# A hybrid attention encoder: the f16 high parts of the transposed latent queries written by ScalarE, the low parts by VectorE

## The chip, the cores and the metric
The kernel runs on one core of a Trainium2 chip. A core has TensorE for matrix products and transposes, VectorE, ScalarE and GpSimd for elementwise work, and SyncE, which here issues all transfers. Each has its own queue and works it off in order; they meet at semaphores. The metric is the device time in microseconds (us) of one execution. Products write to PSUM, which has 8 banks; everything else lies in SBUF.

## The reference, cut to what matters
Two layers run over two sequences, one of 512 tokens and one of 1024, with shared weights. Group A of a layer is latent attention: the queries come from a low-rank latent, get a rotary part, and meet the keys of 8 heads; group B is grouped-query attention with 8 query heads.

```python
def mixer_layer(x, c, t, row, col, ...):
    h = rms_norm(x, g_norm) * (1 + scale[:, None, :]) + shift[:, None, :]
    proj = h @ w_in            # q_lat, kv_lat, k_rope, z_a, q_b, k_b, v_b, z_b
    qa = (rms_norm(q_lat, g_qa) @ w_uq).reshape(B, S, MLA_HEADS, MLA_QK_DIM).transpose(0, 2, 1, 3)
    qa = jnp.concatenate([qa[..., :MLA_NOPE_DIM], rotate(qa[..., MLA_NOPE_DIM:], t)], axis=-1)
    ...
    oa = block_attention(qa[:, :, None], ka, va, MLA_SCALE)
    ya = heads_to_tokens(oa) * jax.nn.silu(z_a)
    ...
    ob = block_attention(qb, kb, vb, GQA_SCALE)
    yb = heads_to_tokens(ob) * jax.nn.silu(z_b)
    out = jnp.concatenate([ya, yb], axis=-1) @ w_out
    return x + gate[:, None, :] * out
```

## The kernel before, in words
Four phases follow each other: layer 0 and layer 1, each first for the sequence of 512 tokens (a short phase, 4 tiles of 128 tokens) and then for that of 1024 (a long phase, 8 tiles). In the code `q` is the phase, `l` the layer, `r` is 1 in a long phase. A phase begins with key steps, which make keys and values of all tiles. The last key step also prepares the queries of tile 0 (`DRAIN_ROUNDS`, lines 82 to 86); it is called the drain here. Then come the tiles.

A tile has 16 slots, one for each head: heads 0 to 7 are of group A, 8 to 15 of group B. In slot h TensorE multiplies the scores of head h + 2 (`scores`, L739), turns the probabilities of head h (`turn`, transposes, L721) and mixes the values of a head before (`mix`, L972). VectorE reduces the scores to their maximum (`row_max`, L1374, and L1377 for its scale). ScalarE takes the exponential (L1620). In f32 a probability is carried as two f16 numbers: ScalarE writes the high part from PSUM (L1632), and VectorE subtracts it and writes the low part (`move_pt`, L1390). In the long phases the even heads' probabilities are turned by DMA instead: ScalarE copies them to f16 (L1626), VectorE makes the low part (L1397), and SyncE issues the turn (L664).

Between these stand side products, which the tables `FINISH`, `GATE_A`, `OWN`, `PREPARE` (lines 65 to 72) put into slots, the same for every engine: out0 and out1 are the output product of the tile before (slots 11 to 14, not in the first tile of a phase), z_a and z_b the gates, y_a^T and y_b^T the transposes of the attention's result. `PREPARE` makes the queries of the next tile, so it is absent in the last tile of a phase. Its last two, q_a^T0 behind the head work of slot 12 and q_a^T1 behind that of slot 14, transpose the latent queries of heads 0 to 3 and 4 to 7 into PSUM, 96 rows by 4 x 128 columns. `query_out` (L1312) takes them out: `split` (L1255) has VectorE write `high = f16(ps * scale)` (L1257), wait for it, and write `low = f16(ps * scale - high)` (L1258), both into `QTa`. There are 48 such pairs: 8 in the four drains, 12 in tiles of the short phases, 28 in tiles of the long ones. The next tile's first scores (heads 0 to 3 of it, in slots 14 and on) need q_a^T0 out of PSUM, which VectorE tells by `mm_free`.

ScalarE, in a slot, first does what the heads need (L1632 and L1620), then its share of the slot's side products (its `side`, until now only the tanh of the gates, `gate_tanh`, L1601), and last, in the short phases, a high part of the input weights (L1566), in slots 4, 6, ... 14 of the third tile and 0, 2, ... 14 of the fourth (`W_SPLIT_SLOTS`, line 61). The keys in the key steps are already written as the change writes the queries: high by ScalarE (L1531), low by VectorE (L1291).

In the first short phase three further side products per tile make the modulation of layer 1 (`ada0` to `ada2`, L749 and L1037).

Of the kernel before, what the change touches and what calls it, by code (L numbers as in the profile page):

```python
# [22 lines left out]
ACT = mybir.ActivationFunctionType  # L23
# [11 lines left out]
QK = NOPE + ROPE  # L35
# [84 lines left out]
def encoder(nc, x_prompt, x_sample, c_prompt, c_sample, w_ada, b_ada, g_norm, w_in, g_qa, w_uq,  # L120
# [21 lines left out]
    with ExitStack() as ctx:  # L142
# [175 lines left out]
        def turn_bank(S, h, c):  # L318
# [6 lines left out]
            "wuq_ready", "wukv_ready", "wout_ready",  # L325
            "x_loaded0", "x_loaded1", "h_stored0", "h_stored1", "h_loaded", "x_rstd", "x_squared", "xn_ready", "mm_ready", "mm_free",
            "kv_row_ready", "kv_squared", "kv_hat", "k_rope_ready", "k_dup_ready", "k_high",
            "ql_squared", "ql_hat", "qb_squared", "qb_ready", "qa_ready", "z_tanh",
            "p_high", "p_low", "p_turned", "scores_ready", "max_ready", "exp_done", "tr_ready", "pt_high", "pt_low", "pv_done",
            "weights1_loaded", "weights1_top", "maxima_local", "maxima_ready", "gains_ready",  # L330
            "w_top_local", "w_top_ready", "in_scales", "w_high", "w_low", "w_stored0", "w_stored1", "w_parts_loaded",
# [687 lines left out]
        def _(dve):  # L1019
# [114 lines left out]
            for q, (l, r) in enumerate(inst):  # L1134
# [177 lines left out]
                def query_out(name, i, ps):  # L1312
# [14 lines left out]
                    elif name == "q_lat^T":  # L1327
                        last = nc.vector.tensor_copy(qlT, blocks[:, 0:2, :])
                    elif name in ("q_up0", "q_up1"):
                        last = nc.vector.tensor_scalar(q_row[:, 4 * c:4 * c + 4, :],  # L1330
                                                       ps[:, 0:4 * QK].rearrange("p (h d) -> p h d", h=4),
                                                       MLA_SCALE, None, ALU.mult)
                    elif name in ("q_a^T0", "q_a^T1"):
                        last = split(QTa[0:QK, 0, 4 * c:4 * c + 4, :], QTa[0:QK, 1, 4 * c:4 * c + 4, :], blocks[0:QK],
                                     q_scale[0:QK, l:l + 1])
                    elif name in ("q_b^T0", "q_b^T1"):
                        last = nc.vector.tensor_copy(QTb[:, 4 * c:4 * c + 4, :], blocks)
                    elif name in ("y_a^T", "y_b^T"):
                        a = int(name == "y_b^T")
                        if r:  # L1340
                            high, low = (yT_parts[:, part, 4 * a:4 * a + 4, :] for part in (0, 1))
                            then(nc.vector.tensor_copy(high, blocks))
                            last = nc.vector.tensor_tensor(low, blocks, high, ALU.subtract)  # L1343
                        else:
                            last = nc.vector.tensor_copy(yT[:, 4 * a:4 * a + 4, :], blocks)
                    else:
                        if c == 0:
                            dve.wait_ge(s["out_loaded"], 16 * (b0 + i + 1))
                        half = x_out[:, c * BANK:(c + 1) * BANK]
                        if r:  # L1350
                            last = nc.vector.scalar_tensor_tensor(out=half, in0=ps, scalar=y_unscale[:, i % 2:i % 2 + 1], in1=half,
                                                                  op0=ALU.mult, op1=ALU.add)
                        else:
                            last = nc.vector.tensor_tensor(half, ps, half, ALU.add)
# [131 lines left out]
        def _(act):  # L1486
# [21 lines left out]
            for q, (l, r) in enumerate(inst):  # L1508
# [87 lines left out]
                def gate_tanh(name, n, bank):  # L1596
                    if name in ("z_a", "z_b"):
                        a = int(name == "z_b")
                        act.wait_ge(s["mm_ready"], n)
                        half = in_unscale[:, l, 1:2] if r else 0.5  # L1600
                        nc.scalar.activation(G[:, a * MIX:(a + 1) * MIX], psum[:, bank, :], ACT.Tanh, scale=half) \  # L1601
                            .then_inc(s["z_tanh"], 1)

                def final_square(i):
                    act.wait_ge(s["mm_free"], at["out1"])
# [331 lines left out]
```

## Time and profile before
| | us |
|---|---|
| median of 3 runs | 2233.83 |
| lowest, highest | 2233.15, 2234.62 |
| the profiled execution | 2229.66 |
| its span, first to last instruction | 2227.6 |
| TensorE busy | 1984.4 |
| VectorE busy | 1588.0 |
| ScalarE busy | 1027.2 |
| GpSimd busy | 845.7 |

The profile is of one execution, so what is counted in it is set against 2229.66. A timeline row gives the start and the length in us, the engine, the line of the kernel, the operation with what it writes and reads, how many instructions the row merges, and in square brackets how long the engine was idle before it and which instruction ended that.

### The profile page before, as it was taken

What the parts mean: (1) busy time and instruction counts of PE and PEld (TensorE: products, weight loads), DVE (VectorE), ACT (ScalarE), POOL (GpSimd) and SP (SyncE); (2) the same over time, 40 slices, a digit from 0 to 9 for tenths busy, and PEclk for the clock granted to TensorE, in tenths of its full rate; (3) what the DMA queues carried; (4) which work ended last, traced back from release to release, by engine and by line L of the source; (5) the groups of instructions that cost most, each with busy time, mean ns of one, the idle gap of its engine ahead of it and who ended that gap; (6) DMA issues with size and microseconds to landing.
All of it is one profiled execution on the core that took longest, in us unless ns stands there. A gap on an engine that the chain in (4) does not pass through costs nothing.

```text
span 2227.6 us, 40522 instructions
## 1 busy us (share of the span) xinstructions
PE 1984.4 (89%) x15994; PEld 1179.1 (53%) x15994; DVE 1588.0 (71%) x2634; ACT 1027.2 (46%) x2110; POOL 845.7 (38%) x1343
## 2 busy tenths in 40 slices
PE   4888998998799999999898899879878999999987
PEld 1445554454556565656554555445445565556554
DVE  4668766596877777777755776648678777777774
ACT  1224345344555555555522434525365555555553
POOL 0663240395522233133145533119742332233220
PEclk8999999999999999999999999989999999999998
DMA  9812134561534343443481001346144334443443
GB/s 326 321 48 74 60 105 163 193 224 35 131 77 84 81 80 77 86 86 67 89 321 61 13 34 50 123 169 252 55 115 97 84 77 88 94 86 77 86 86 86
DMA packets 344752, 248.48 MB, mean 112 GB/s; under 512 B 273418, under 2 KB 299120, under 8 KB 344564
## 3 DMA queue, kind: packets, MB, share of 16 engines
q1 hardware_dynamic: 344566, 245.91, 40.3%
q8 instruction: 128, 2.10, 0.4%
q14 instruction: 58, 0.48, 0.1%
HBM read 130.50 MB, written 39.88 MB: 76 GB/s over the span
## 4 chain that ended last, share of the span: by engine, by line
PE 56%; DVE 21%; DMA 13%; ACT 5%; issue 3%; SPq 2%; POOL 1%; DVEq 0%; ACTq 0%; POOLq 0%
PE psum L739 28%; DMA region<-hT 10%; PE psum L730 6%; PE psum L732 6%; PE psum L731 6%; PE psum L721 5%; PE psum L972 5%; DVE nmax L1374 3%; DVE hT L1397 2%; DVE hT L1080 2%; DVE region L1390 2%; DMA hT<-h_transposed 2%; ACT hT L1626 1%; DVE region L1325 1%; ACT region L1601 1%
## 5 line engine op out<-in xcount | busy, mean ns | idle before, releaser
L1374 DVE TENSOR_REDUCE nmax<-psum 128x1 f32<-128x1024 f32 (+1 forms) x384 | 398.6, 1038 | 20.7 <-PE psum L739 19.0
L721 PE MATMUL psum<-ident,region 128*128 128x128 f32 (+2 forms) x2200 | 314.4, 282 | 64.3 <-ACT region L1620 18.7
L721 PEld LDWEIGHTS psum<-ident,region 128*128 128x128 f32 (+2 forms) x2200 | 248.8, 142 | 117.0 <-issue 57.1
L1632 ACT ACTIVATE PT_next<-psum 128x512 f16<-128x512 f32 x256 | 140.4, 593 | 310.5 <-PE psum L721 310.2
L739 PE MATMUL psum<-KTa,region 96*128 96x512 f16 x960 | 247.1, 390 | 20.8 <-DVE region L1258 13.4
L1689 POOL TENSOR_TENSOR region<-region,rope_sb 128x64 f32<-128x64 f32 (+3 forms) x384 | 163.0, 445 | 269.2 <-DVE region L1330 259.2
L739 PE MATMUL psum<-Wq,hT 128*128 128x512 f32 (+1 forms) x512 | 202.6, 542 | 0.0
L730 PE MATMUL psum<-Wq,hT 128*128 128x512 f16 (+1 forms) x512 | 181.7, 355 | 16.0 <-DVE region L1343 9.0
L1390 DVE TENSOR_TENSOR PT_next<-psum,PT_next 128x512 f16<-128x512 f32 x256 | 164.3, 683 | 38.7 <-ACT PT_next L1632 38.5
L739 PE MATMUL psum<-KTb,region 128*128 128x512 f16 x640 | 171.6, 383 | 18.2 <-ACT xn L1620 12.8
L1397 DVE TENSOR_TENSOR hT<-xn,hT 128x1024 f16<-128x1024 f32 x112 | 148.7, 1327 | 46.7 <-ACT hT L1626 45.8
L732 PE MATMUL psum<-Wq,hT 128*128 128x512 f16 (+1 forms) x512 | 181.1, 354 | 0.0
L731 PE MATMUL psum<-Wq,hT 128*128 128x512 f16 (+1 forms) x512 | 181.1, 354 | 0.0
L1493 ACT ACTIVATE junk<-region 128x64 bf16<-128x64 f32 (+3 forms) x300 | 87.2, 294 | 193.5 <-DVE region L1276 124.7
L1620 ACT ACTIVATE region<-psum,nmax,scalars 128x1024 f32<-128x1024 f32 (+1 forms) x128 | 126.2, 986 | 107.3 <-DVE nmax L1377 105.7
L1620 ACT ACTIVATE region<-psum,nmax,unscale 128x1024 f32<-128x1024 f32 (+1 forms) x128 | 125.6, 982 | 104.0 <-DVE nmax L1377 103.8
L1626 ACT ACTIVATE hT<-xn 128x1024 f16<-128x1024 f32 x112 | 118.4, 1057 | 108.4 <-DMA region<-hT 107.5
L1689 POOL TENSOR_TENSOR scalars<-scalars 128x1 f32<-128x1 f32 x32 | 6.5, 226 | 423.7 <-ACT region L1620 423.7
L739 PEld LDWEIGHTS psum<-KTa,region 96*128 96x128 f16 x960 | 92.7, 100 | 125.3 <-issue 28.6
L739 PE MATMUL psum<-region,hT 128*128 128x416 f32 x384 | 144.3, 530 | 12.7 <-DVE Vb L1258 8.6
L739 PEld LDWEIGHTS psum<-Wq,hT 128*128 128x128 f32 x512 | 93.6, 190 | 75.3 <-issue 71.7
L1325 DVE SCALAR_TENSOR_TENSOR region<-region,psum 128x512 f32<-128x512 f32 x48 | 33.0, 688 | 136.9 <-ACT region L1601 136.9
(202 smaller groups left out, 3890.8 us busy)
## 6 DMA issues: line engine op xcount, KB each, us to landing
w_in_parts<-parts SPq DMA_DIRECT2D x28, 512.0 KB, 2.8
Wq<-w_in_parts SPq DMA_DIRECT2D x16, 896.0 KB, 7.0
Wq<-in_w_in SPq DMA_DIRECT2D x6, 2048.0 KB, 14.9
hT<-h_transposed SPq DMA_DIRECT2D x24, 512.0 KB, 4.3
Va<-in_w_ada SPq DMA_DIRECT2D x12, 1024.0 KB, 5.4
Wout<-in_w_out SPq DMA_DIRECT2D x4, 2048.0 KB, 10.5
h_transposed<-parts SPq DMA_DIRECT2D x16, 512.0 KB, 2.9
Wout<-in_w_out SPq DMA_DIRECT2D x16, 512.0 KB, 4.8
```

Of the source, the lines that this page charges most:

```text
L721: return nc.tensor.transpose(out, in_, ident[0:n, 0:n])
L730: nc.tensor.matmul(out, rows[:, 0, k, :], high(k), start=k == 0, stop=False)
L731: nc.tensor.matmul(out, rows[:, 0, k, :], low(k), start=False, stop=False)
L732: last = nc.tensor.matmul(out, rows[:, 1, k, :], high(k), start=False, stop=k == KD - 1)
L739: last = nc.tensor.matmul(out, lhsTs[k], rhss[k], start=k == 0, stop=k == n - 1)
L1374: last = nc.vector.reduce_max(nmax[:, h:h + 1], scores_buf(h, S), AX_X, negate=True)
L1390: nc.vector.tensor_tensor(pt(h, S, 1, 4 * c)[:, 0:4, :], psum[:, turn_bank(S, h, c), :].rearrange("p (c n) -> p c n", c=4), pt(h, S, 0, 4 ...
L1397: nc.vector.tensor_tensor(p_rows[:, S:2 * S], probs_buf(h, S, i == NT - 1), p_rows[:, 0:S], ALU.subtract).then_inc(s["p_low"], 1)
L1620: nc.scalar.activation(probs_buf(h, S, i == NT - 1), scores_buf(h, S), ACT.Exp, bias=nmax[:, h:h + 1], scale=scale, accum_out=sums[:, h:h ...
L1626: nc.scalar.activation(p_rows[:, 0:S], probs_buf(h, S, i == NT - 1), ACT.Copy).then_inc(s["p_high"], 1)
L1632: nc.scalar.activation(pt(h, S, 0, 4 * c)[:, 0:4, :], psum[:, turn_bank(S, h, c), :].rearrange("p (c n) -> p c n", c=4), ACT.Copy).then_in ...
L1689: mul = lambda out, a, b: nc.gpsimd.tensor_tensor(out, a, b, ALU.mult)
```

## The change
For q_a^T0 and q_a^T1 ScalarE writes the high part, with a scale that it reads from memory, as soon as the transposes are in PSUM (`mm_ready`). It says so by a new semaphore, `qa_high`. VectorE waits for that and writes the low part alone. On ScalarE the copy stands in `gate_tanh`, so it comes where the slot's side products come, ahead of the weights' high part.

```diff
@@ -1331,8 +1331,10 @@
                     elif name in ("q_a^T0", "q_a^T1"):
-                        last = split(QTa[0:QK, 0, 4 * c:4 * c + 4, :], QTa[0:QK, 1, 4 * c:4 * c + 4, :], blocks[0:QK],
-                                     q_scale[0:QK, l:l + 1])
+                        dve.wait_ge(s["qa_high"], 2 * (b0 + i) + c + 1)
+                        last = nc.vector.scalar_tensor_tensor(out=QTa[0:QK, 1, 4 * c:4 * c + 4, :], in0=blocks[0:QK],
+                                                              scalar=q_scale[0:QK, l:l + 1], in1=QTa[0:QK, 0, 4 * c:4 * c + 4, :],
+                                                              op0=ALU.mult, op1=ALU.subtract)
@@ -1600,6 +1602,11 @@
                         nc.scalar.activation(G[:, a * MIX:(a + 1) * MIX], psum[:, bank, :], ACT.Tanh, scale=half) \
                             .then_inc(s["z_tanh"], 1)
+                    if name in ("q_a^T0", "q_a^T1"):
+                        c = 4 * int(name[-1])
+                        act.wait_ge(s["mm_ready"], n)
+                        nc.scalar.activation(QTa[0:QK, 0, c:c + 4, :], psum[0:QK, bank, :].rearrange("p (h n) -> p h n", h=4),
+                                             ACT.Copy, scale=q_scale[0:QK, l:l + 1]).then_inc(s["qa_high"], 1)
```

Nothing moves on TensorE, GpSimd and SyncE. Lines behind the edits shift: VectorE's L1374 becomes L1376, ScalarE's L1620 becomes L1627. In the rows below `region` holds the queries and, under the same name, the probabilities and gates.

VectorE in the drain of the first phase, before, from the evacuation of q_up0 and q_up1 (L1330) to the first maxima:

```order
L1330 TENSOR_SCALAR region<-psum 128x384 x2
L1325 SCALAR_TENSOR_TENSOR region<-region,psum 128x512
L1257 TENSOR_SCALAR region<-psum,scalars 96x512
L1258 SCALAR_TENSOR_TENSOR region<-psum,scalars,region 96x512
L1257 TENSOR_SCALAR region<-psum,scalars 96x512
L1258 SCALAR_TENSOR_TENSOR region<-psum,scalars,region 96x512
L1374 TENSOR_REDUCE nmax<-psum 128x1
```

and now:

```order
L1330 TENSOR_SCALAR region<-psum 128x384 x2
L1325 SCALAR_TENSOR_TENSOR region<-region,psum 128x512
L1335 SCALAR_TENSOR_TENSOR region<-psum,scalars,region 96x512 x2
L1376 TENSOR_REDUCE nmax<-psum 128x1
L1379 TENSOR_SCALAR nmax<-nmax,scalars 128x1
```

The two high parts are gone from between the gate (L1325) and the first maximum.

ScalarE in the third tile of the first phase, slots 12 to 15, before: exponentials (L1620), high parts of turned probabilities (L1632) and of the weights (L1566):

```order
L1632 ACTIVATE region<-psum 128x512
L1566 ACTIVATE parts<-Wq,in_scale 128x2x512
L1620 ACTIVATE region,sums<-psum,nmax,unscale 128x512
L1632 ACTIVATE region<-psum 128x512
L1620 ACTIVATE region,sums<-psum,nmax,unscale 128x512
L1632 ACTIVATE region<-psum 128x512
L1566 ACTIVATE parts<-Wq,in_scale 128x2x512
L1620 ACTIVATE region,sums<-psum,nmax,scalars 128x512
```

and now, with L1627, L1639 and L1568 for the same lines:

```order
L1639 ACTIVATE region<-psum 128x512
L1608 ACTIVATE region<-psum,scalars 96x512
L1568 ACTIVATE parts<-Wq,in_scale 128x2x512
L1627 ACTIVATE region,sums<-psum,nmax,unscale 128x512
L1639 ACTIVATE region<-psum 128x512
L1627 ACTIVATE region,sums<-psum,nmax,unscale 128x512
L1639 ACTIVATE region<-psum 128x512
L1608 ACTIVATE region<-psum,scalars 96x512
L1568 ACTIVATE parts<-Wq,in_scale 128x2x512
L1627 ACTIVATE region,sums<-psum,nmax,scalars 128x512
```

The copies of the queries (L1608) stand ahead of the weights' high part and of the exponential of the next slot.

## Rows read from the trace of the kernel before
**Rows 1.** The page, part 1 (busy us, share of span, instructions) and part 4:

```profile
PE 1984.4 (89%) x15994; PEld 1179.1 (53%) x15994; DVE 1588.0 (71%) x2634; ACT 1027.2 (46%) x2110; POOL 845.7 (38%) x1343
...
PE 56%; DVE 21%; DMA 13%; ACT 5%; issue 3%; SPq 2%; POOL 1%; DVEq 0%; ACTq 0%; POOLq 0%
```

**Rows 2.** Groups by line and shape (busy us, mean ns | idle before); a timeline row, ScalarE:

```profile
L1257 DVE TENSOR_SCALAR region<-psum,scalars 96x512 f16<-96x512 f32 x48 | 35.6, 742 | 25.8 <-PE psum L721 25.8
...
L1531 ACT ACTIVATE KTa<-psum,scalars 96x512 f16<-96x512 f32 x48 | 30.4, 676 | 32.0 <-PE psum L721 31.4
...
510.82 1.26 ACT L1531 ACTIVATE KTa<-psum,scalars 96x512 f16<-96x512 f32 x2 [2.84 <-PE psum L721]
```

**Rows 3.** Timeline of VectorE, drain of the first phase:

```profile
122.28 0.69 DVE L1325 SCALAR_TENSOR_TENSOR region<-region,psum 128x512 f32<-128x512 f32 x1 [7.02 <-ACT region L1601]
122.89 0.74 DVE L1257 TENSOR_SCALAR region<-psum,scalars 96x512 f16<-96x512 f32 x1
123.67 0.75 DVE L1258 SCALAR_TENSOR_TENSOR region<-psum,scalars,region 96x512 f16<-96x512 f32 x1
124.33 0.74 DVE L1257 TENSOR_SCALAR region<-psum,scalars 96x512 f16<-96x512 f32 x1
...
125.77 0.68 DVE L1374 TENSOR_REDUCE nmax<-psum 128x1 f32<-128x512 f32 x1
```

**Rows 4.** Timeline of ScalarE, the same drain:

```profile
121.58 0.60 ACT L1601 ACTIVATE region<-psum 128x512 f32<-128x512 f32 x1 [9.77 <-PE psum L739]
126.73 0.78 ACT L1620 ACTIVATE region<-psum,nmax,scalars 128x512 f32<-128x512 f32 x1 [4.56 <-DVE nmax L1377]
```

**Rows 5.** Timeline of TensorE, the same drain:

```profile
124.47 1.47 PE L739 MATMUL psum<-KTa,region 96*128 96x512 f16 x6 [2.06 <-DVE region L1258]
127.66 1.12 PE L721 MATMUL psum<-ident,region 128*128 128x128 f32 x4 [1.72 <-ACT region L1620]
```

**Rows 6.** Timeline of VectorE, drain of the second phase:

```profile
523.86 1.23 DVE L1374 TENSOR_REDUCE nmax<-psum 128x1 f32<-128x1024 f32 x1 [0.20 <-PE psum L739]
```

**Rows 7.** Timeline of TensorE, first tile of the third phase:

```profile
1248.73 1.05 PE L721 MATMUL psum<-ident,region 128*96 128x128 f32 x8
...
1251.44 0.81 PE L739 MATMUL psum<-KTa,region 96*128 96x512 f16 x3 [0.40 <-DVE region L1258]
...
1257.19 0.52 PE L972 MATMUL psum<-Vb,region 128*128 128x64 f16 x12 [0.42 <-DVE region L1390]
```

**Rows 8.** Timeline of TensorE, second tile of the third phase:

```profile
1329.78 0.52 PE L972 MATMUL psum<-Vb,region 128*128 128x64 f16 x12 [0.88 <-DVE region L1390]
```

**Rows 9.** Timelines, third tiles of the first and third phase:

```profile
326.50 1.14 ACT L1566 ACTIVATE parts<-Wq,in_scale 128x1024 f16<-128x1024 f32 x1
331.07 0.78 ACT L1620 ACTIVATE region<-psum,nmax,scalars 128x512 f32<-128x512 f32 x1 [3.43 <-DVE nmax L1377]
...
330.25 1.06 PE L721 MATMUL psum<-ident,region 128*96 128x128 f32 x8
...
332.14 1.07 PE L721 MATMUL psum<-ident,region 128*128 128x128 f32 x8
...
1401.13 0.52 PE L972 MATMUL psum<-Vb,region 128*128 128x64 f16 x12 [0.72 <-DVE region L1390]
```

**Rows 10.** Timelines, slot 14 of a tile of the second phase:

```profile
895.52 1.49 PE L721 MATMUL psum<-ident,region 128*96 128x128 f32 x12
...
898.94 1.47 PE L739 MATMUL psum<-KTa,region 96*128 96x512 f16 x6 [0.19 <-ACT xn L1620]
...
896.18 0.75 DVE L1257 TENSOR_SCALAR region<-psum,scalars 96x512 f16<-96x512 f32 x1 [1.10 <-PE psum L721]
...
896.62 1.09 ACT L1632 ACTIVATE PT_next<-psum 128x512 f16<-128x512 f32 x2 [5.13 <-PE psum L721]
```

**Rows 11.** Timeline of TensorE, first tile of the fourth phase:

```profile
1683.38 0.87 PE L972 MATMUL psum<-Vb,region 128*128 128x64 f16 x24 [0.34 <-DMA region<-hT]
```

**Rows 12.** Stretches (busy us and instructions per engine, PEclk, DMA share, GB/s), drain of phase 1:

```profile
125.00:130.00 5.00, 3.28 (x25) 1.32 (x23) 2.44 (x6) 2.31 (x5) 4.07 (x5) 0.61 0.01 2
130.00:135.00 5.00, 4.53 (x35) 2.48 (x28) 4.18 (x8) 1.35 (x3) 0.00 (x0) 0.71 0.59 198
```

More of the change, by code:

```diff
@@ L327, in encoder @@
             "kv_row_ready", "kv_squared", "kv_hat", "k_rope_ready", "k_dup_ready", "k_high",
-            "ql_squared", "ql_hat", "qb_squared", "qb_ready", "qa_ready", "z_tanh",
+            "ql_squared", "ql_hat", "qb_squared", "qb_ready", "qa_ready", "qa_high", "z_tanh",
             "p_high", "p_low", "p_turned", "scores_ready", "max_ready", "exp_done", "tr_ready", "pt_high", "pt_low", "pv_done",
```

## The prediction
> **What bounds the kernel now.** I read the page's busy shares and the chain that ended last first [rows 1]: TensorE is busy for 89% of the span and has 56% of the chain, VectorE 71% and 21%, ScalarE 46% and 5%. So the change takes work off the second engine and gives it to one with much room. But shares don't say where TensorE waits for VectorE, nor where it waits for ScalarE. So I went through the timelines around all 48 writes of a high part. They lie in four kinds of place: 8 in the last key step of the four phases (the drain), 12 in tiles of the two short phases (512 tokens), 28 in tiles of the two long ones (1024 tokens).
>
> **What the edit itself costs.** VectorE loses 48 multiplies of 742 ns [rows 2]; a pair of writes runs 0.78 us apart [rows 3]. ScalarE gains 48 copies. The nearest row is its own write of the high parts of the keys, the same 96x512 from PSUM with a scale from memory: 676 ns [rows 2]. Two in a row take 1.26 us [rows 2], so one holds the queue for 1.26 - 0.68 = 0.58 us; I use 0.59. The sum of busy time falls by 48 x (742 - 676) ns = 3 us, which decides nothing: VectorE's low part now waits for ScalarE's high part.
> The two rows put ScalarE ahead, 676 ns against 742. The Trainium skill (ScalarE: Activation LUTs, Rules for kernel authors) says to use VectorE and not ScalarE for a multiply, as VectorE can be up to about 3 times faster per element; by that rule this change would lose time, by the rows it costs ScalarE less than it saves VectorE. The rule's case is rival D.
>
> **The drains.** Here ScalarE is idle. In the first phase VectorE ends the gate product at 122.97, then writes high, low, high, low and reduces the first row of scores right behind, at 125.77 [rows 3]. ScalarE has ended the gate's tanh at 122.18 and does nothing until 126.73 [rows 4]; TensorE waits 2.06 us for the first low part and 1.72 us for the first exponential [rows 5]. After the change ScalarE writes both high parts from about 122.1 to 123.3, behind the tanh. VectorE then writes both low parts from 122.89 to about 124.3. TensorE starts the scores 0.78 us earlier, at 123.69. Its six matmuls last 1.47 us, the first head's three some 0.8, so they are done at 124.5. The reduction starts at 124.55 instead of 125.77: 1.2 us earlier. The third phase shows the same rows. **Short drains: 2 x 1.2 = 2.4 us.**
> In the long drains VectorE waits for the scores before it reduces [rows 6], so only the earlier start of the scores counts: **2 x 0.77 = 1.5 us.** What is late next is the exponential's own chain, and it moves as a whole.
>
> **First tiles of the short phases.** No output product runs there, so VectorE sets the pace. TensorE waits for the low part of q_a^T0 and, in the third phase, for the low probabilities of head 15 [rows 7]. ScalarE must now place a copy between exponentials. In the third phase q_a^T0 is in PSUM at about 1249.3 (four of the eight transposes begun at 1248.73), when exponential 14 is ready too, so that one starts 0.6 us later. VectorE's low part starts behind the copy, at 1250.08. Before, it started at 1250.55 (TensorE's 1251.44, less 0.75 and the 0.14 us between a low part's end and TensorE's start). So 0.47 us of gain is left. At q_a^T1 the exponential that follows would have waited for VectorE anyway; there the gain grows to 0.93 us, at the product that starts behind the wait for head 15. In the first phase exponential 14 isn't ready before the copy ends, and I get one pitch, 0.78 us. **Together 1.7 us.**
>
> **Second tiles of the short phases.** TensorE is fed by the 3.7 us output products, and VectorE's saving is idle time, with one exception: in the third phase TensorE waits 0.88 us for the low probabilities of head 15 [rows 8]. That wait shortens by 0.73 us, ScalarE being late by only 0.35 us there. **0.7 us.**
>
> **Third tiles of the short phases.** Here the new wait has something queued behind it. In slots 12 and 14 ScalarE also writes a high part of the input weights (L1566), and the new copy stands ahead of it. Before, that ran at 326.50, while TensorE multiplied; exponential 0 started at 331.07, as soon as its maximum was there [rows 9]. Now ScalarE sits at its wait until q_a^T1 is in PSUM (about 330.8, four of the eight transposes begun at 330.25), copies until 331.5, writes the weights until 332.6, and starts the exponential at about 332.48: 1.4 us late. Behind it TensorE turns the probabilities of head 0, which it began at about 332.65 (the second four from 332.14) and will begin at about 333.35. **A loss of 0.7 us in the first phase.** In the third phase TensorE also waits 0.72 us later on for the low part of head 15 [rows 9], which doesn't move, so the loss is swallowed. In slot 12 a 3.7 us product covers the same delay. If that cover were gone, it would be 1.4 us at each of four places.
>
> **Long tiles.** Of the 14 with writes, 12 look alike [rows 10]. VectorE waits for the transposes of q_a^T1 and writes high at 896.18 and, one pitch later, low at 896.96. ScalarE is idle until the first turned block at 896.62. After the change ScalarE copies from about 896.17 and is free at 896.76. VectorE's low part starts between 896.87 and 896.96. So VectorE gains nothing that anyone waits for, and ScalarE's blocks and exponential 0 come 0.14 us late (bounds: 0, if it starts a little sooner, and 0.59, a full copy). TensorE waits for exactly this exponential, 0.19 us, before the scores of head 2 [rows 10], in all 12 tiles. The waits that follow in the tile hang on TensorE itself, so nothing swallows it. **A loss of 12 x 0.14 = 1.7 us.** q_a^T0, two slots earlier, delays exponential 14 as much, but an output product of 2.6 us covers that. In the first tiles of the long phases VectorE gains 0.78 us, but in the fourth phase TensorE then waits for a DMA [rows 11]; I put them at 0 to 0.3 us each, and take nothing.
>
> **The sum.** Gains 2.4 + 1.5 + 1.7 + 0.7 = 6.3 us; losses 0.7 + 1.7 = 2.4 us; net 3.9 us. The profiled execution took 2229.66 us, with a span of 2227.6, and would take 2225.8. The median of the runs shown is 4.2 us above it, so I subtract from that: 2233.8 - 3.9 = **2229.9 us**, 0.17% faster. About 0.2%, or 4.5 us, is what a measurement of this kernel can tell from no change.
>
> **Rivals.**
> (A) *The clock gives more back.* After the waits of a short drain TensorE's granted clock is 0.61 and then 0.71 for ten microseconds [rows 12]; its two levels are 1.2 and 2.4 GHz, and before the fall it had idled 2.06 us, then 1.72. With the first wait down to 1.3 us the fall may come later or not at all. It costs 3.28 x 0.39 + 4.53 x 0.29 = 2.6 us per short drain. With two of them gone, or two and a like amount in the long phases: 5 to 10 us more, some of it hidden, so 2220 to 2226, point 2224. For it: the wait is nearly halved. Against: the second wait, for the exponential, keeps its length.
> (B) *The drains' gain is lost.* The first tiles of the long phases run in part on DMAs (probabilities turned by DMA, output weights stored and fetched), and a wait there may take what the drain gave. Then the sum is 6.3 - 3.9 - 2.4 = 0: 2233.8. Against it: those DMAs are started by the engines that move earlier.
> (C) *ScalarE's queue becomes the bound, the other side.* If the copy is passed on whole before exponential 0 in the 12 long tiles (0.59 instead of 0.14: 7.1 us), and the third tiles of the short phases lose 1.4 us at two places, the losses are 9.9 us against 6.3: 2237.4. With the gains of the drains halved as well, 2239.3. It decides from a copy that starts at 896.3 or later, or a delay above 0.4 us. Against it: ScalarE shows 3 to 5 us of idle time ahead of these copies, and only the transposes hold them.
> (D) *ScalarE takes three times VectorE's 742 ns for a copy*, 2.2 us. It would then be free 1.7 us late instead of 0.14 in each of the 12 long tiles, 21 us of loss, and the time about 2250. The 48 writes of L1531 leave it 1 in 100. This is what the Trainium skill's rule above would make of it.
> (E) *The change doesn't do what it says*: the new waits are those of one high part per low part, so it does; no chance of its own.
>
> **How the numbers follow.** The main case has 0.53: 0.20 of it below 2229.4 (faster by over 0.2%), 0.33 above. A has 0.19, all faster. B has 0.18, all within 0.2%. C has 0.09 and D 0.01, 0.08 of the two slower. That gives faster 0.39, within 0.2% 0.53, slower 0.08. The range goes from 2225, which takes in the better half of the main case and the near part of A, to 2235, which takes in B and the near part of C; some 2 in 10 lie outside, mostly below.
>
> **What would show it.** 48 copies of about 676 ns on ScalarE, and none of the 742 ns writes on VectorE. In the short drains TensorE's wait falls from 2.06 to about 1.3 us, and the first exponential starts 3.9 us behind the tanh's start instead of 5.15. In the long tiles the 0.19 us wait grows to about 0.33. The weight write in slot 14 of the third tile of the first phase starts behind the q_a^T1 copy. The first tile of the third phase is some 0.9 us shorter. I am wrong if the long tiles gain, if the clock after the drains stays at full, or if exponential 0 is late by half a microsecond.

## The result, and the profile after

| | before | changed |
|---|---|---|
| median, us (runs) | 2233.49 (4) | 2218.48 (4) |
| lowest, highest | 2231.52, 2234.62 | 2213.86, 2220.39 |
| the profiled execution | 2229.66 | 2220.39 |
| its span | 2227.6 | 2218.3 |

The ratio is 0.9931, with a 95% interval of 0.9913 to 0.9949: the change makes the kernel 0.7% faster, 15 us by these medians. In two later comparisons it was 0.9941 (0.9926 to 0.9956) and 0.9954 (0.994 to 0.9968). I had predicted 2229.9 us in a range of 2225 to 2235; the time lies below the range. So the question is where three to four times the predicted gain came from. The two profiled executions lie only 9.3 us apart: one tile of the second phase, for one, took 59.96 us before and 62.08 in the changed kernel. What is counted in these two adds up to 9.3 us and not to 15.

The page of the changed kernel, parts 1 and 4, against [rows 1]:

```profile
PE 1981.5 (89%) x15994; PEld 1179.7 (53%) x15994; DVE 1554.5 (70%) x2586; ACT 1054.1 (48%) x2158; POOL 844.1 (38%) x1343
...
PE 59%; DVE 19%; DMA 12%; ACT 5%; issue 3%; SPq 1%; POOL 1%; DVEq 0%; ACTq 0%; POOLq 0%
```

VectorE lost 33.5 us of work, ScalarE gained 26.9. The groups of the two instructions that write a query part now, by line and shape, against [rows 2]:

```profile
L1335 DVE SCALAR_TENSOR_TENSOR region<-psum,scalars,region 96x512 f16<-96x512 f32 x48 | 35.4, 744 | 47.7 <-ACT region L1608 47.4
...
L1608 ACT ACTIVATE region<-psum,scalars 96x512 f16<-96x512 f32 x48 | 32.3, 682 | 141.4 <-PE psum L721 141.4
```

The copy takes 682 ns (676 was the estimate). All of ScalarE's idle time in front of the copies, 141.4 us, ends with TensorE's transposes; nothing else held them up while ScalarE was free.

The drain of the first phase, timelines of all three engines, against [rows 3 to 5]:

```profile
121.89 0.60 ACT L1603 ACTIVATE region<-psum 128x512 f32<-128x512 f32 x1 [10.28 <-PE psum L739]
122.39 1.25 ACT L1608 ACTIVATE region<-psum,scalars 96x512 f16<-96x512 f32 x2
122.60 0.69 DVE L1325 SCALAR_TENSOR_TENSOR region<-region,psum 128x512 f32<-128x512 f32 x1 [7.02 <-ACT region L1603]
123.20 1.40 DVE L1335 SCALAR_TENSOR_TENSOR region<-psum,scalars,region 96x512 f16<-96x512 f32 x2
124.00 1.47 PE L739 MATMUL psum<-KTa,region 96*128 96x512 f16 x6 [1.27 <-DVE region L1335]
124.94 0.69 DVE L1376 TENSOR_REDUCE nmax<-psum 128x1 f32<-128x512 f32 x1 [0.33 <-PE psum L739]
125.91 0.78 ACT L1627 ACTIVATE region<-psum,nmax,scalars 128x512 f32<-128x512 f32 x1 [2.27 <-DVE nmax L1379]
126.83 1.06 PE L721 MATMUL psum<-ident,region 128*128 128x128 f32 x4 [1.36 <-ACT region L1627]
```

The copies start beside VectorE's gate product and have ended 0.44 us after VectorE begins its first low part. TensorE's first wait falls from 2.06 to 1.27 us, and the exponential starts 4.0 us behind the tanh instead of 5.15. This is as the prediction has it.

To see where the rest came from I set the times of VectorE's gate products (L1325) against each other. There are two per tile, with nothing of the change in them. The table has the time from the gate product of a drain (z_a) to the next one (z_b, in tile 0), in the profiled execution of each kernel:

| us | phase 1 | phase 2 | phase 3 | phase 4 |
|---|---|---|---|---|
| before | 25.57 | 31.98 | 23.20 | 32.95 |
| changed | 24.37 | 30.56 | 22.06 | 26.56 |
| predicted shift | -1.2 | -0.77 | -1.2 | -0.77 |
| found | -1.20 | -1.42 | -1.14 | -6.39 |

The short drains are right to a tenth. The fourth phase holds the surprise: 6.4 us where I had 0.8. Its rows, kernel before, VectorE, TensorE and GpSimd:

```profile
1594.92 0.69 DVE L1325 SCALAR_TENSOR_TENSOR region<-region,psum 128x512 f32<-128x512 f32 x1 [5.42 <-ACT region L1601]
1597.19 4.44 PE L739 MATMUL psum<-KTa,region 96*128 96x512 f16 x12 [2.23 <-DVE region L1258]
1599.93 1.22 DVE L1374 TENSOR_REDUCE nmax<-psum 128x1 f32<-128x1024 f32 x1 [1.45 <-PE psum L739]
1603.49 15.83 POOL L1689 TENSOR_TENSOR Wout<-Wout,region 128x1024 f32<-128x1024 f32 x6
1603.86 3.07 DVE L1397 TENSOR_TENSOR hT<-xn,hT 128x1024 f16<-128x1024 f32 x1 [0.71 <-ACT hT L1626]
1612.39 2.43 DVE L1397 TENSOR_TENSOR hT<-xn,hT 128x1024 f16<-128x1024 f32 x1 [1.51 <-ACT hT L1626]
1627.87 0.69 DVE L1325 SCALAR_TENSOR_TENSOR region<-region,psum 128x512 f32<-128x512 f32 x1 [1.91 <-ACT region L1601]
```

and of the changed kernel:

```profile
1592.17 0.69 DVE L1325 SCALAR_TENSOR_TENSOR region<-region,psum 128x512 f32<-128x512 f32 x1 [5.42 <-ACT region L1603]
1593.66 2.75 PE L739 MATMUL psum<-KTa,region 96*128 96x512 f16 x12 [1.45 <-DVE region L1335]
1595.15 1.22 DVE L1376 TENSOR_REDUCE nmax<-psum 128x1 f32<-128x1024 f32 x1 [0.98 <-PE psum L739]
1599.08 1.57 DVE L1399 TENSOR_TENSOR hT<-xn,hT 128x1024 f16<-128x1024 f32 x1 [1.07 <-ACT hT L1633]
1601.62 15.85 POOL L1696 TENSOR_TENSOR Wout<-Wout,region 128x1024 f32<-128x1024 f32 x6
1606.10 1.27 DVE L1399 TENSOR_TENSOR hT<-xn,hT 128x1024 f16<-128x1024 f32 x1 [1.18 <-ACT hT L1633]
1618.73 0.69 DVE L1325 SCALAR_TENSOR_TENSOR region<-region,psum 128x512 f32<-128x512 f32 x1 [1.92 <-ACT region L1603]
```

Three things differ. The scores start 1.49 us behind the gate product instead of 2.27: that is the 0.78 us of the prediction. The same twelve matmuls take 2.75 us instead of 4.44. And the low parts of whole rows of probabilities (L1397, now L1399) take 1.57 and 1.27 us instead of 3.07 and 2.43. Before, the first of them started 0.37 us after GpSimd began to multiply the output weights (`Wout`, six in a row); now it has ended when GpSimd begins. The second one still runs beside GpSimd and takes 1.27 us all the same; the part on GpSimd below says why.

Both times the granted clock (the column behind the engines) goes along. Stretches of 8 us from the gate product on, before:

```profile
1595.00:1603.00 8.00, 4.64 (x13) 1.65 (x14) 6.15 (x9) 1.53 (x3) 7.53 (x10) 0.79 0.00 0
1603.00:1611.00 8.00, 4.95 (x26) 2.40 (x25) 7.10 (x8) 4.39 (x7) 8.00 (x4) 0.99 0.35 66
1611.00:1619.00 8.00, 5.88 (x66) 4.63 (x65) 5.66 (x6) 4.23 (x6) 8.00 (x4) 0.71 0.36 68
```

and changed:

```profile
1592.00:1600.00 8.00, 4.94 (x19) 1.80 (x18) 5.71 (x8) 4.51 (x7) 7.53 (x10) 0.88 0.00 0
1600.00:1608.00 8.00, 7.08 (x78) 4.70 (x76) 6.62 (x9) 4.75 (x10) 8.00 (x4) 0.91 0.35 68
1608.00:1616.00 8.00, 6.51 (x32) 3.22 (x33) 6.88 (x9) 5.66 (x8) 8.00 (x4) 1.00 0.35 66
```

In the changed kernel the scores' matmuls run ahead of the fall: 0.88 and 0.91 stand for a clock that falls behind them. Over the whole span the clock rises too: a mean of 0.969 to 0.970 in all comparisons for the kernel before, 0.9745 and 0.9753 in the two later comparisons for the changed one. Over 35 runs of the kernel before, a run with 0.001 more of it was 1.0 us shorter, so of a gain of 11 to 15 us some 5 go with the clock. Which is cause and which is effect those numbers don't tell. So there were two candidates besides the 3.9 us: the clock, and GpSimd beside VectorE's low parts.

### The profile page after: what moved, and what is told of

Read it like the earlier page. It is cut to its first block, busy times and chain, and to the rows that moved or that the text cites. A ratio compares the mean times of both kernels' runs of the same rounds, so it can differ in the third digit from the quotient of the medians.

```text
span 2218.3 us, 40570 instructions
## 1 busy us (share of the span) xinstructions
PE 1981.5 (89%) x15994; PEld 1179.7 (53%) x15994; DVE 1554.5 (70%) x2586; ACT 1054.1 (48%) x2158; POOL 844.1 (38%) x1343
## 4 chain that ended last, share of the span: by engine, by line
PE 59%; DVE 19%; DMA 12%; ACT 5%; issue 3%; SPq 1%; POOL 1%; DVEq 0%; ACTq 0%; POOLq 0%
PE psum L739 29%; DMA region<-hT 8%; PE psum L730 6%; PE psum L731 6%; PE psum L732 6%; PE psum L972 6%; PE psum L721 6%; DVE nmax L1376 3%; DVE hT L1080 2%; DVE hT L1399 2%; DVE region L1392 2%; DMA hT<-h_transposed 2%; DVE region L1325 1%; ACT region L1603 1%; ACT hT L1633 1%
## 5 line engine op out<-in xcount | busy, mean ns | idle before, releaser
L1376 DVE TENSOR_REDUCE nmax<-psum 128x1 f32<-128x1024 f32 (+1 forms) x384 | 398.7, 1038 | 17.0 <-PE psum L739 15.1
L1639 ACT ACTIVATE PT_next<-psum 128x512 f16<-128x512 f32 x256 | 139.8, 591 | 193.7 <-PE psum L721 193.4
L1399 DVE TENSOR_TENSOR hT<-xn,hT 128x1024 f16<-128x1024 f32 x112 | 148.0, 1322 | 46.8 <-ACT hT L1633 45.4
L1627 ACT ACTIVATE region<-psum,nmax,scalars 128x1024 f32<-128x1024 f32 (+1 forms) x128 | 126.1, 985 | 80.6 <-DVE nmax L1379 80.4
L1627 ACT ACTIVATE region<-psum,nmax,unscale 128x1024 f32<-128x1024 f32 (+1 forms) x128 | 125.7, 982 | 79.9 <-DVE nmax L1379 79.6
L1325 DVE SCALAR_TENSOR_TENSOR region<-region,psum 128x512 f32<-128x512 f32 x48 | 33.0, 687 | 134.6 <-ACT region L1603 134.6
## 6 DMA issues: line engine op xcount, KB each, us to landing
Wq<-in_w_in SPq DMA_DIRECT2D x6, 2048.0 KB, 14.4
Wout<-in_w_out SPq DMA_DIRECT2D x4, 2048.0 KB, 11.3
```

What stands on the lines that cost most here:

```text
L1376: last = nc.vector.reduce_max(nmax[:, h:h + 1], scores_buf(h, S), AX_X, negate=True)
L1399: nc.vector.tensor_tensor(p_rows[:, S:2 * S], probs_buf(h, S, i == NT - 1), p_rows[:, 0:S], ALU.subtract).then_inc(s["p_low"], 1)
L1627: nc.scalar.activation(probs_buf(h, S, i == NT - 1), scores_buf(h, S), ACT.Exp, bias=nmax[:, h:h + 1], scale=scale, accum_out=sums[:, h:h ...
L1639: nc.scalar.activation(pt(h, S, 0, 4 * c)[:, 0:4, :], psum[:, turn_bank(S, h, c), :].rearrange("p (c n) -> p c n", c=4), ACT.Copy).then_in ...
```

## The experiments

All are built from the changed kernel with a condition on the 48 places. Where it is false, VectorE writes both parts as before, and a counter gives `qa_high` its values:

```diff
+        def high_by_act(drain, i, r, c):     # tile i, r = 1: long phase
+            return True
...
-                        dve.wait_ge(s["qa_high"], 2 * (b0 + i) + c + 1)
+                        if high_by_act(drain, i, r, c):
+                            dve.wait_ge(s["qa_high"], qa_count.step())
...
+                        else:
+                            last = split(...)
```

Each was timed beside the kernel before. The clock is the mean granted clock over its runs; what stands behind ± is the standard error of a mean, here and below.

| | runs | mean us | ratio to before (95%) | clock |
|---|---|---|---|---|
| before, beside e1 to e4 | 35 | 2232.7 ± 0.6 | | 0.9693 |
| e1_drains | 12 | 2222.6 ± 1.3 | 0.9953 (0.9936 to 0.997) | 0.9729 |
| e2_tiles | 12 | 2228.4 ± 1.3 | 0.9975 (0.9958 to 0.9992) | 0.9715 |
| e3_long | 12 | 2230.8 ± 1.0 | 0.999 (0.9975 to 1.0006) | 0.9701 |
| e4_fill_before | 12 | 2224.7 ± 1.2 | 0.9961 (0.9945 to 0.9977) | 0.9759 |
| before, beside e5 to e8 | 15 | 2232.6 ± 0.8 | | 0.9689 |
| e5_after | 6 | 2219.8 ± 1.6 | 0.9941 (0.9926 to 0.9956) | 0.9745 |
| e6_fill_after | 5 | 2218.4 ± 0.6 | 0.9935 (0.9923 to 0.9946) | 0.9748 |
| e7_nogate_before | 10 | 2226.1 ± 1.1 | 0.9971 (0.9958 to 0.9984) | 0.9712 |
| e8_nogate_after | 5 | 2216.0 ± 1.2 | 0.9924 (0.9911 to 0.9937) | 0.9766 |
| before, beside e9 to e12 | 23 | 2232.8 ± 0.6 | | 0.9701 |
| e9_drains_slow | 12 | 2232.8 ± 1.1 | 0.9999 (0.9986 to 1.0012) | 0.9688 |
| e10_long_drains | 12 | 2225.6 ± 1.5 | 0.9974 (0.996 to 0.9988) | 0.9736 |
| e11_select | 5 | 2221.3 ± 1.2 | 0.9953 (0.9941 to 0.9966) | 0.9742 |
| e12_after | 6 | 2221.5 ± 1.5 | 0.9954 (0.994 to 0.9968) | 0.9753 |

And the stretch from a drain's gate product to the next (us, one profiled execution each, same reading as above):

| | phase 1 | phase 2 | phase 3 | phase 4 |
|---|---|---|---|---|
| before | 25.57 | 31.98 | 23.20 | 32.95 |
| e1_drains | 24.39 | 30.54 | 22.06 | 26.56 |
| e2_tiles | 25.57 | 32.96 | 23.19 | 32.96 |
| e3_long | 25.56 | 30.65 | 23.20 | 32.94 |
| e4_fill_before | 24.27 | 31.98 | 22.10 | 30.66 |
| e5_after | 24.31 | 26.62 | 20.96 | 26.55 |
| e6_fill_after | 25.22 | 26.63 | 20.96 | 26.54 |
| e7_nogate_before | 25.56 | 28.35 | 23.19 | 29.91 |
| e8_nogate_after | 24.31 | 26.61 | 22.05 | 26.52 |
| e9_drains_slow | 25.57 | 30.67 | 23.19 | 31.96 |
| e10_long_drains | 25.57 | 26.61 | 23.20 | 26.55 |
| e11_select | 24.27 | 30.55 | 22.06 | 26.54 |
| e12_after | 24.43 | 30.55 | 22.06 | 26.54 |

### Which places the gain comes from

```diff
 def high_by_act(drain, i, r, c):
-    return True
+    return drain                       # e1_drains
+    return not drain                   # e2_tiles
+    return not drain and r == 1        # e3_long
+    return drain and r == 1            # e10_long_drains
```

> ScalarE writes the high part in the four drains only (8 copies); the 40 in the tiles stay with VectorE. Theory 1 (the drains give their 3.9 us and the clock of TensorE gives back more behind their shorter waits): 9 to 14 us below before, and most of the gain of the whole change. Theory 2 (the clock is no part of it; the tiles gain what I counted as lost): 3 to 5 us below before.

> ScalarE writes the high part in the 40 places inside tiles; the four drains stay with VectorE. Theory 1: 0 to 2 us below before (2.4 us gained in the short tiles, 0.7 lost in a third tile, 1.7 lost in the long tiles). Theory 2: 9 to 12 us below before.

> ScalarE writes the high part in the 28 places inside long tiles alone. Theory 1: 1 to 2 us above before, each of 12 tiles 0.14 us longer. Theory 2: the long tiles gain, 3 us or more below before.

> High parts by ScalarE in the drains of the two long phases alone (4 of 48); everything else as before. By the sum of the prediction these two drains are worth 1.5 us (2 x 0.77). By the reading that I now hold, an earlier start behind a long drain also lifts the granted clock and takes VectorE's low parts of whole probability rows off GpSimd's multiplies: the stretch of phase 4 from the gate product to z_b goes from 32.95 to about 26.6 us, that of phase 2 from 32.0 to about 30.5, in all 7.8 us, and the time is 6 to 9 us below before, most of what all four drains gave (8.9).

Against the means of before, the drains alone gave 10.1 us, the tiles alone 4.3, more than the 0 to 2 expected; together 14.4, and the whole change 12.8 ± 1.8 (e5). So they add up within their errors, and 8 of 48 writes bring most of it. The two drains of the long phases alone gave 7.2 us: more than all of my sum, and in line with the 7.8 us that these two stretches shrank by in the changed kernel (1.42 + 6.39). In the profiled execution of e10 itself they shrank by 11.8 us, and that execution, 2219.57, is 6 us below the mean of its runs; more on this in the part on GpSimd. For the long tiles alone the interval of the ratio, 0.9975 to 1.0006, holds 1, so no gain is resolved. The sum had a loss of 1.7 us there, a ratio of 1.0008; with the 1.0 us that the rows show the first long tiles to gain, a net loss of 0.7 us would fit.

### Whether the start decides, or who writes

VectorE keeps its old length in the drains with a write that the low part overwrites, while ScalarE writes the high part:

```diff
+    return drain
...
                             dve.wait_ge(s["qa_high"], qa_count.step())
+                            then(nc.vector.tensor_scalar(QTa[0:QK, 1, 4 * c:4 * c + 4, :], blocks[0:QK],
+                                                         q_scale[0:QK, l:l + 1], None, ALU.mult))
```

> As the kernel that is changed in the four drains alone (8.9 us below before), but ahead of each low part VectorE also writes a product of the same form and size as the high part (96x512, f32 PSUM to f16), which the low part then overwrites. So ScalarE writes the high part, and VectorE has its old length. If the drains gain because VectorE's path is 0.74 us shorter per part, with all that follows from being earlier (clock, work of GpSimd beside it), the gain is gone: within 2 us of before, the stretch from the gate product of the drain to z_b of the first tile at its old 23.2, 25.6, 32 and 33 us. If it matters only who writes the high part (SBUF writes of VectorE, its port), the gain stays: 7 to 10 us below before.

The gain is gone: ratio 0.9999, with 3.1 us as the most that the interval leaves of it. The drain of the first phase has its old rows, to 0.03 us ([rows 3] and [rows 5] from the gate product on):

```profile
122.26 0.69 DVE L1328 SCALAR_TENSOR_TENSOR region<-region,psum 128x512 f32<-128x512 f32 x1 [7.01 <-ACT region L1613]
...
124.45 1.47 PE L742 MATMUL psum<-KTa,region 96*128 96x512 f16 x6 [2.06 <-DVE region L1341]
```

So the drains' gain, within that error, hangs on VectorE being 0.74 us shorter per part. The stretches also vary by themselves. With the old start, and neither idle matmuls nor GpSimd's work changed (before, e2, e3, e9), phase 2 is 30.65 to 32.96 us and phase 4 31.96 to 32.96; no kernel with the early start is above 26.56 in phase 4. In phase 2 it is 30.55 in four profiles and 26.6 in four. There the gain was mostly missing in the first profile of the changed kernel.

### The clock

Idle matmuls, 128x512 in f16 into a free bank, where TensorE waits in the drains: of the kernel before (8 and 6), and of the changed one (4 and 6).

```diff
                 key_steps(NT, key_step)
+                def fill(n):
+                    for _ in range(n):
+                        nc.tensor.matmul(psum[:, T_BANK + 1, :], ident16[:, :], KTb[:, 0, 0, 0:BANK], start=True, stop=True)
+                fill(8)                # 4 in e6_fill_after
                 scores(0, 0)
                 scores(1, 0)
+                fill(6)
```

> The kernel before, with 8 idle matmuls (f16, 128x512, result unused) put on TensorE ahead of the first scores of each phase and 6 behind the second, so that it is busy in the two waits of each drain. No write moves. Theory 1 (what the granted clock takes after the drains is worth several us): the clock stays at full behind the drains and the time is 4 to 10 us below before, with no wait of VectorE shortened. Theory 2 (the clock is no part of it): within 1 us of before, or above it by what the matmuls overrun their waits, up to 2 us.

> The changed kernel again, on the chip and beside the runs of before of the next three, for a mean over more executions. If drains and tiles add up (10.1 and 4.3 us by the means of their runs), 12 to 16 us below before.

> The changed kernel with 4 idle matmuls ahead of the first scores of each phase and 6 behind the second. Theory 1 (part of the change's gain is granted clock given back, part of it is still lost behind the second wait): 2 to 6 us below the changed kernel, less than the 8 us that the matmuls gave the kernel before. Rival (clock and waits are separate accounts): the same 8 us.

With idle matmuls and nothing else the kernel before became 8.0 us faster, and the clock rose from 0.9693 to 0.9759. Its first 16 us behind the gate product of phase 4:

```profile
1591.00:1599.00 8.00, 7.18 (x35) 2.99 (x33) 6.34 (x10) 2.58 (x5) 7.53 (x10) 1.00 0.00 0
1599.00:1607.00 8.00, 5.91 (x74) 3.69 (x72) 6.29 (x8) 5.01 (x8) 8.00 (x4) 1.00 0.38 68
```

0.79 and 0.99 have become 1.00, and the stretch falls by 2.3 us in phase 4, by 1.3 and 1.1 in the short phases, by nothing in phase 2. In the changed kernel 4 and 6 of them bring 1.4 ± 1.7 us. So part of the change's gain is this one: shorter waits of TensorE cost less clock behind them. The twelve matmuls of the scores in the long drains say the same: behind a wait of 1.45 us they took 2.75 us in all 14 places of the seven profiles with the early start and no idle matmuls, behind one of 2.23 us 4.18 to 5.28 in eight of ten places and 2.75 in two (before in phase 2, e9 in phase 4). So the long wait does not always cost the clock.

The 1.4 us are below the 2 to 6 that I expected and not resolved from nothing. So the two don't add: either brings the stretch of phase 1 to 24.3, and with both it was 25.2. Nor are the 2.3 us of phase 4 the clock's alone. With the scores done sooner VectorE's first two low parts start sooner too, and take 2.01 and 2.32 us instead of 3.07 and 2.43: 1.2 us of the 2.3 are GpSimd's doing, next.

### GpSimd beside the low parts

GpSimd multiplies only 8 of the 1024 columns of the output weights in the long phases, in both kernels; its other work stays:

```diff
-                    last = mul(Wout[:, k, :], Wout[:, k, :], gate)
+                    w = 8 if r else D
+                    last = mul(Wout[:, k, 0:w], Wout[:, k, 0:w], gate[:, 0:w])
```

> The kernel before, but GpSimd multiplies only 8 of 1024 columns of each chunk of the output weights by the gate in the long phases, so it is idle behind the drains there (the output is not the reference's). Theory 3 (VectorE's low parts of whole probability rows, two SBUF inputs, run 0.3 to 1.9 us longer while GpSimd works): they all last 1.2 us behind the drains, and the kernel is 3 to 6 us below before. Rival (their length has another cause): no change in their length.

> The changed kernel with the same work left out on GpSimd. Theory 3: the stretch behind the drain of the fourth phase shrinks by no more than 3 us against e7 (0.8 for the earlier scores, the rest clock), where the full kernels show 6.4. Rival: 6.4 us again.

Of the kernel before this took 6.5 us away, a bit more than expected. VectorE's first two low parts in phase 4, with the old start:

```profile
1598.28 1.27 DVE L1407 TENSOR_TENSOR hT<-xn,hT 128x1024 f16<-128x1024 f32 x1 [0.67 <-ACT hT L1641]
...
1605.01 1.22 DVE L1407 TENSOR_TENSOR hT<-xn,hT 128x1024 f16<-128x1024 f32 x1 [1.51 <-ACT hT L1641]
```

3.07 and 2.43 us have become 1.27 and 1.22, and the stretch falls from 32.95 to 29.91. So the long low parts were GpSimd's doing. The Trainium skill (SBUF — State Buffer, Who interferes with whom) has the rule: a VectorE instruction with both inputs in SBUF contends with a GpSimd instruction that reads SBUF. The trace agrees: this low part reads two SBUF tensors. In the changed kernel the stretch of phase 4 is the same with and without the multiply (26.55, 26.52): the contention costs nothing there any more, although the third low part still takes 2.21 us.

Beside GpSimd's multiplies a low part isn't always long. By the rows it depends on which of the two starts first. Here is the second low part in phase 2, with GpSimd's third multiply: the changed kernel's first profile, then e5, the same kernel:

```profile
534.01 3.46 DVE L1399 TENSOR_TENSOR hT<-xn,hT 128x1024 f16<-128x1024 f32 x1 [1.26 <-ACT hT L1633]
534.03 2.35 POOL L1696 TENSOR_TENSOR Wout<-Wout,region 128x1024 f32<-128x1024 f32 x1
...
534.24 1.22 DVE L1399 TENSOR_TENSOR hT<-xn,hT 128x1024 f16<-128x1024 f32 x1 [1.28 <-ACT hT L1633]
534.29 3.39 POOL L1696 TENSOR_TENSOR Wout<-Wout,region 128x1024 f32<-128x1024 f32 x1
```

Each time one of them has the length that it has elsewhere, and the other is longer. Where VectorE's start is 0.04 us or more ahead of GpSimd's (e5, e6, e10) the low part takes 1.22 us; where it is at most 0.02 us ahead (the changed kernel's first profile, e1, e11, e12) it takes 3.42 to 3.46. These are just the profiles with 26.6 and with 30.55 us in phase 2. The fourth with 26.6, e8, has no full multiply there. So in phase 2 a few hundredths of a microsecond decide, over 2.2 us at once, and which way it falls is luck. The other 1.7 us come later in the stretch, where TensorE's granted clock is 0.57 or 0.58 from 20 to 24 us behind the gate product in the four slow ones and 1.00 in the others. No run sets this start on purpose, so that is a reading of eight profiles. In phase 4 VectorE is 0.12 us or more ahead in all seven profiles of the early start with the full multiply, and the gain is there each time.

Between e7 and e8, where those multiplies are out of the way in both, the change is still worth 10.1 ± 1.6 us, 7.5 of it in the four stretches (phase 4: 3.4, where I expected 3 at most). So 2.7 us of the 12.8 hang on GpSimd, as far as the error of 2.4 lets one say, and the rest is there without it. In phase 4 the scores' matmuls took 4.44 us in e7 and 2.75 in e8, and the granted clock of the first 8 us was 0.79 and 1.00.

### Keeping only what gains

```diff
 def high_by_act(drain, i, r, c):
-    return True
+    return drain or (r == 0 and i < 2)
```

> The changed kernel, but VectorE writes both parts, as before, wherever the change was read as a loss: in the third tiles of the short phases and in all tiles of the long phases (32 of the 48 places). ScalarE keeps the drains and the first two tiles of the short phases. Read from the rows, the third tile of the first phase gets its 0.8 us back and the 12 long tiles 0.1 to 0.2 each; the first tiles of the long phases lose their 0.4 to 0.6 each. Net 1 to 2 us below the changed kernel, 2216 to 2219. If the long tiles gain by the change through something that the rows don't show (in the long tiles alone it measured 2 us below before, not resolved), this one is 1 to 3 us above the changed kernel instead.

> The changed kernel again, for comparison with the three beside it: 13 to 15 us below before.

The changed kernel was 11.3 us below before this time, a little less than the 13 to 15 expected. The two are alike, 2221.3 and 2221.5. The third tile of phase 1 did come back to 60.35 us, from 61.17, but 1 to 2 us in all can't be told from nothing with five or six runs that lie 7 to 8 us apart. No kernel that I ran with the whole computation is shown to beat the change.

## Why the prediction was wrong, point by point

**The copy, right.** 682 ns against the 676 of the row that it was priced from. Rival D is out: on this shape, f32 in PSUM to f16, VectorE's own write took 742. I had stretched the rule of the Trainium skill (ScalarE: Activation LUTs, Rules for kernel authors): its factor of up to 3 is for bf16 and VectorE's fast mode.

**The short drains, right in size.** 2.4 us predicted, 1.20 + 1.14 = 2.34 found, and in phase 1 the first reduction starts 1.15 us earlier behind the gate product. In phase 3 the start is worth that also with the clock at 1.00 on both sides: 22.10 us in e4, 20.96 in e6. In phase 1 this isn't separated: idle matmuls alone took 1.3 us off that stretch too (e4), and in e6, at 25.22, the clock falls later, to 0.63 and 0.69 from 10 to 20 us behind the gate product.

**The long drains: here the sum failed.** The step read: "so only the earlier start of the scores counts: 2 x 0.77 = 1.5 us. What is late next is the exponential's own chain, and it moves as a whole." The first half holds: the scores start 0.78 us earlier. But the chain doesn't move as a whole, since two things in it depend on when it runs. In phase 4 its matmuls ran at a granted clock of 0.79, and two low parts of VectorE ran beside GpSimd's multiplies. The sum put both at nothing. The runs price them in one order: 32.95 us before, 29.91 without the multiplies (e7), 26.52 with the early start as well (e8), 26.56 with the multiplies back. That is 3.0 us for GpSimd, 0.78 for the start and 2.6 for what follows it, in the main the clock, together the 6.4 found. The parts are not independent, so in another order they come out otherwise: in the changed kernel the multiplies cost phase 4 nothing, of the 2.3 us of e4 1.2 are shorter low parts, and e9, with the old start at a clock of 1.00 in the first 8 us and a first low part of 2.01 us, had only 1.0 of the 6.4. For the two long drains together the sum had 1.5 us, and e10 measured 7.2 ± 1.6. I had read one row of a long drain, in phase 2, and none in phase 4. The rows that tell, 3.07 us for an instruction that takes 1.22 elsewhere, were in the trace of before.

**First tiles of the short phases, right in size.** Predicted 0.78 and 0.93; from the gate products of drain and tile, 47.96 to 47.18 and 45.02 to 44.31: 0.78 and 0.71. **Second tiles**: 0.7 predicted in phase 3, 0.66 found; also 0.21 in phase 1, where I had none.

**Third tiles, right.** ScalarE and TensorE in phase 1, changed kernel, against [rows 9]:

```profile
329.02 0.68 ACT L1608 ACTIVATE region<-psum,scalars 96x512 f16<-96x512 f32 x1 [4.29 <-PE psum L721]
329.60 1.14 ACT L1568 ACTIVATE parts<-Wq,in_scale 128x1024 f16<-128x1024 f32 x1
330.64 0.77 ACT L1627 ACTIVATE region<-psum,nmax,scalars 128x512 f32<-128x512 f32 x1
...
331.56 0.66 PE L721 MATMUL psum<-ident,region 128*128 128x128 f32 x4 [0.67 <-ACT region L1627]
```

The weights' high part now stands between the copy and exponential 0. The tile is 0.83 us longer (0.7 predicted), and that of phase 3 0.07 (0 predicted).

**Long tiles: the size right, the total not shown.** Slot 14 of a tile in phase 2, against [rows 10]:

```profile
896.00 0.68 ACT L1608 ACTIVATE region<-psum,scalars 96x512 f16<-96x512 f32 x1 [4.69 <-PE psum L721]
896.58 1.07 ACT L1639 ACTIVATE PT_next<-psum 128x512 f16<-128x512 f32 x2
896.78 0.75 DVE L1335 SCALAR_TENSOR_TENSOR region<-psum,scalars,region 96x512 f16<-96x512 f32 x1 [1.89 <-ACT region L1608]
...
898.89 1.47 PE L739 MATMUL psum<-KTa,region 96*128 96x512 f16 x6 [0.32 <-ACT xn L1627]
```

The wait went from 0.19 to 0.32 us, as predicted (0.33), and so it did in 11 of the 12 tiles; in the twelfth it is 0.29. The two quietest pairs of tiles are 0.18 and 0.11 us longer. But long tiles vary by 1 us and more from one execution to the next, and in the time of the whole kernel e3 and e11 resolve no loss. Their first tiles gained 0.37 and 0.61 us; I had taken nothing, with a bound of 0.3.

**Rival A, the clock,** had 0.19 and named 2224. Its mechanism exists, as e4 shows, but not where I looked first. The stretches behind the short drain, which stood at 0.61 and 0.71 before [rows 12], now read:

```profile
125.00:130.00 5.00, 3.64 (x24) 1.19 (x22) 1.88 (x5) 2.31 (x5) 4.40 (x6) 0.69 0.00 2
130.00:135.00 5.00, 3.53 (x29) 1.94 (x27) 4.79 (x10) 1.36 (x3) 0.58 (x1) 0.97 0.63 210
```

The clock did come back there, and the stretch still shrank by just the 1.2 us. It paid in phase 4, 2.6 us with what else moved there. Against A I had said that the second wait keeps its length; it was no ground, as it fell from 1.72 to 1.36 us too. **B**, the drains' gain lost, and **C**, ScalarE as the bound, are out: the drains alone gave 10.1 us (e1), and the long tiles cost at most 1.3 us by the interval of e3, where C had 7.1.

**What stays open.** When the clock falls in a long drain: with the same wait of 2.23 us it fell during the scores in eight places and not in two. How often VectorE wins the start in phase 2: the means mix executions of both kinds, and only the profiled ones show which they are. The tiles alone gave 4.3 ± 1.5 us, and their rows add up to less: 2.4 in the short phases and 1.0 in the first tiles of the long ones, minus 0.8 in the third tile and some 1.7 in the long tiles. The rest may be the clock, which stood at 0.9715 against 0.9693; this is argued, not shown.

## What to carry to other kernels

- "The chain moves as a whole" is a claim about everything that it passes. Before pricing a shift, compare the length of each instruction of the chain with the mean of its group: one that takes 3.07 us where its group has 1.33 meets something there, and moving it can be worth more than what was removed. It can also be lost again: in phase 2 the start of one instruction, 0.02 us or 0.04 us ahead of GpSimd's, went with 3.9 us.
- Where TensorE idles and its granted clock is below 1 behind that, price the shift with the clock as an own term, in every phase, not only in the one that was read first. Idle matmuls in the wait show its size, with all that moves behind it: here half of what they gave in phase 4 was VectorE's low parts meeting less of GpSimd.
- To tell "who does it" from "when it is done", keep the new engine and put the removed time back as a dummy. Here one such run closed the question.

## What the hardware showed that I had not expected

- An elementwise instruction of VectorE with two inputs in SBUF, 128x1024, took 1.22 to 1.27 us in e7, with GpSimd's multiplies all but gone. Beside the full multiplies it took as little where it started 0.04 to 0.15 us ahead of one, whose 2.35 us then became 3.3 to 3.4, and up to 3.46 us elsewhere. Two such instructions cost 3.0 us of one stretch of the kernel.
- Fourteen idle matmuls per drain, work that nobody needs, made the kernel before 8.0 us faster (0.36%). The same twelve matmuls of 96x512 took 4.44 us in a stretch at a granted clock of 0.79; behind a wait shorter by 0.78 us they took 2.75 in 14 places of 14. The two levels are 1.2 and 2.4 GHz.
- A start 0.74 us earlier per part at four places, 8 parts, moved the time by 10 us.
